# Attention in three steps a slot apart, low halves of the weight tiles on VectorE, low-rank products spread over one tile, and the forget sums as one key row

**Profiler page.** How to read it: one execution, slowest core, us unless ns; L and a number is a source line. 1 busy time by engine, 2 the same in 40 slices (tenths; PEclk the granted TensorE clock), 3 DMA queues, 4 the chain that set the end, 5 groups by cost and what they waited for, 6 DMA issues and landing times.

```text
span 1490.3 us, 35011 instructions
## 1 busy us (share of the span) xinstructions
PE 1412.6 (95%) x11507; PEld 1346.1 (90%) x11507; DVE 989.9 (66%) x2286; ACT 687.0 (46%) x1454; POOL 538.6 (36%) x675
## 2 busy tenths in 40 slices
PE   7989988987899999999999999999999999999996
PEld 5976777767799899999999999999999999999996
DVE  5434685576659999368888888875555555555555
ACT  3454633232334566654444444443544444454444
POOL 5122241221055999776666666663000000000000
PEclk9998999999999999999999999999999999999998
DMA  3361120001232444444344344344555555555552
GB/s 118 116 177 43 43 72 3 3 3 46 76 125 100 136 136 136 133 134 120 120 120 120 120 120 120 120 134 113 148 150 148 151 148 148 149 148 151 150 148 85
DMA packets 85098, 168.69 MB, mean 113 GB/s; under 512 B 9802, under 2 KB 11346, under 8 KB 84906
## 3 DMA queue, kind: packets, MB, share of 16 engines
q1 hardware_dynamic: 85034, 167.81, 37.7%
HBM read 164.80 MB, written 2.97 MB: 113 GB/s over the span
## 4 chain that ended last, share of the span: by engine, by line
PE 52%; POOL 22%; issue 13%; DVE 9%; ACT 3%; POOLq 1%; DMA 1%; ACTq 0%; SPq 0%; DVEq 0%
POOL hlo L566 22%; PE PS L951 14%; PE PS L953 14%; PE PS L952 14%; PE PS L1047 1%; POOLq L564 1%; PE PS L939 1%; DVE AR L1414 1%; PE PS L1207 1%; PE PS L1217 1%; PE PS L1308 1%; PE PS L946 1%; PE PS L1215 1%; DVE GSD L1572 1%; DVE TT L1414 1%
## 5 line engine op out<-in xcount | busy, mean ns | idle before, releaser
L566 POOL TENSOR_TENSOR hlo<-hraw,hhiq 128x256 fp32r<-128x256 f32 x512 | 398.6, 788 | 142.4 <-ACT hhiq L607 141.6
L951 PE MATMUL PS<-H1h,hhiq 128*128 128x320 f32 x1024 | 343.6, 336 | 11.6 <-POOL hlo L566 9.2
L607 ACT ACTIVATE hhiq<-hraw 128x256 fp32r<-128x256 f32 x512 | 212.4, 417 | 257.5 <-PE PS L953 230.4
L953 PE MATMUL PS<-H1h,hlo 128*128 128x320 f32 x1024 | 316.1, 309 | 0.0
L952 PE MATMUL PS<-H1l,hhiq 128*128 128x320 f32 x1024 | 315.8, 308 | 0.0
L953 PE MATMUL PS<-Wh,hlo 128*128 128x320 f32 x1016 | 314.7, 310 | 0.0
L951 PEld LDWEIGHTS PS<-H1h,hhiq 128*128 128x128 f32 x1024 | 194.2, 190 | 15.6 <-POOL hlo L566 8.1
L952 PEld LDWEIGHTS PS<-H1l,hhiq 128*128 128x128 f32 x1024 | 194.0, 189 | 0.0
L953 PEld LDWEIGHTS PS<-H1h,hlo 128*128 128x128 f32 x1024 | 192.9, 188 | 0.0
L953 PEld LDWEIGHTS PS<-Wh,hlo 128*128 128x128 f32 x1016 | 191.3, 188 | 0.0
L1807 DVE TENSOR_SCALAR oh<-iotak,pair 128x128 f32<-128x128 f32 x320 | 128.3, 401 | 54.0 <-PE PS L1341 43.8
(11 more groups left out here) (325 smaller groups left out, 2666.9 us busy)
## 6 DMA issues: line engine op xcount, KB each, us to landing
hraw<-in_uT SPq DMA_DIRECT2D x256, 256.0 KB, 2.6
hraw<-in_vE SPq DMA_DIRECT2D x254, 256.0 KB, 2.6
wraw<-in_wbig SPq DMA_DIRECT2D x50, 512.0 KB, 3.2
xin<-in_xT SPq DMA_DIRECT2D x4, 336.0 KB, 4.1
out_yT<-XF SPq DMA_DIRECT2D x4, 320.0 KB
ckx<-in_ckT SPq DMA_DIRECT2D x1, 1024.0 KB, 8.3
vs<-in_cv SPq DMA_DIRECT2D x1, 768.0 KB, 10.3
out_ko<-kx SPq DMA_DIRECT2D x1, 672.0 KB
```

Source lines behind the costliest of these rows:

```text
L566: nc.gpsimd.tensor_tensor(hlo[q // 2 % 4][:, cols_], hraw[q // 2 % 4][:, cols_], hhiq[q % 4][:].bitcast(F32), ALU.subtract).then_inc(s_hlo ...
L607: return nc.scalar.activation(out, in_, f, **kw)
L951: mm(out, whi_, xhi, start=start, stop=False)
L953: return mm(out, wlo_, xhi, start=False, stop=stop)
```

**Old kernel.**

| what | value |
|---|---|
| measured, median of 3 | 1493.52 us (1492.97 to 1495.9) |
| the profiled execution: time, span | 1492.05 us, 1490.3 us |
| mean granted clock of TensorE in it | 0.986 |
| busy in the span: PE, DVE, ACT, POOL | 1412.6, 989.9, 687.0, 538.6 us |
| first piece of the chain in the first RWKV tile (item 12) | at 85.31 us |
| first transpose of the recurrence in the chain | at 218.07 us |
| L534, POOL, wlo, 128x1024, x30 in the whole run | 75.6 us, mean 2522 ns |

**Reference program.**

```python
p = h @ w_in                       # 1024 -> 1792 (RWKV) + 1544 (FoX)
# RWKV vectors, before the recurrence
xm = prf + (prev - prf) * rwkv_mix
r, k, v, xw, xa, xg = jnp.split(xm, RWKV_SPLITS, axis=-1)
w = -jax.nn.softplus(-(rwkv_w0 + jnp.tanh(xw) @ rwkv_w2)) - 0.5
a = jax.nn.sigmoid(rwkv_a0 + xa @ rwkv_a2)
g = jax.nn.sigmoid(xg) @ rwkv_g2
kk = heads(k * rwkv_k_k)
kk = kk / jnp.maximum(jnp.linalg.norm(kk, axis=-1, keepdims=True), 1e-12)
k = heads(k * (1.0 + (a - 1.0) * rwkv_k_a))
# FoX attention, 8 heads of 64
c = jnp.swapaxes(jnp.cumsum(logf, axis=1), 1, 2)
s = jnp.einsum('bqhd,bkhd->bhqk', q, k) * scale
s = s + c[:, :, q_offset + start:k_end, None] - c[:, :, None, :k_end]
p = jax.nn.softmax(jnp.where(mask, s, -jnp.inf), axis=-1)
o = jnp.einsum('bhqk,bkhd->bqhd', p, v)
mix = concat(rwkv7(p_r), fox(p_f)) @ w_out
```

**Modification.**

- Attention is in three steps that lie further apart: scores in slot s, transposes of unit s - 2, values of unit s - 3. The probabilities have three buffers in place of two, and VectorE scales them one half tile later.
- The low halves of RWKV tiles 1 to 13 are computed on VectorE; GpSimd keeps items I_WO, I_WO + 1 and those of the query projection after the first.
- The eight low-rank products go in pairs behind the first four steps of tile 3.
- The forget sums are one row of the keys, filled by three DMAs, with a query row of -1, in place of eight rows that GpSimd computes.
- The loads of the cache move ahead, and the stores of K, V and the forget gates move behind the RWKV loads.
- VectorE's channel work of half steps 16 to 24 moves to 13 to 22. Three holds go (2, 13 and 10 products), and the one ahead of the recurrence goes from 30 to 10. The recurrence transposes a, b and k first and v later.

```diff
-KX = HD + H
+KX = HD + 1
-POOL_ITEMS = [*range(I_RW + 1, I_WO + 2), *range(I_WQ + 1, N_ITEMS)]
+POOL_ITEMS = [I_WO, I_WO + 1, *range(I_WQ + 1, N_ITEMS)]
...
-        pr = m.put("pr", [P, 2, KEYS])
+        pr = [m.put("pr0", [P, KEYS]), m.put("pr1", [P, KEYS])]
+        pr.append(at("pr2", [P, KEYS], m.pos + 2 * TC * 4))
...
# sync
-            sp.wait_ge(s_vev, 4)
...          (stores of vp, vs, kx, lf)
+                if i == I_K + 3:
+                    sp.wait_ge(s_logf, 2)
+                    sp.dma_start(kx[HD:KX, :, 0:TP], lf[:, 3, 0:TP]).then_inc(s_negc, 16)
+                    sp.dma_start(kx[HD:KX, :, TP:T],
+                                 lfs[:, 1, PAST:KEYS]).then_inc(s_negc, 16)
+                    sp.dma_start(ckx[HD:KX, :, :], lfs[:, 1, 0:PAST]).then_inc(s_negc, 16)
...
             for i in range(I_RW, I_WO):
                 load(i)
-                if i == I_RW + 3:
-                    sp.dma_start(ckx[0:HD, :, :], ckT).then_inc(s_cache, 16)
+                if i == I_RW:
+                    sp.dma_start(ckx[0:HD, 0:H // 2, :], ckT[:, 0:H // 2, :]).then_inc(s_cache, 16)
+                if i == I_RW + 1:
+                    sp.dma_start(ckx[0:HD, H // 2:H, :], ckT[:, H // 2:H, :]).then_inc(s_cache, 16)
+                if i == I_RW + 2:
                     sp.dma_start(vs[0:HD, 0, :], cv[0:HD, :]).then_inc(s_cache, 16)
                     sp.dma_start(vs[:, 1:4, :], cv[HD:PAST - HD, :].rearrange("(i p) c -> p i c", p=P)).then_inc(s_cache, 16)
+                if i == I_RW + 3:
                     sp.dma_start(vs[0:HD, 4, :], cv[PAST - HD:PAST, :]).then_inc(s_cache, 16)
+                    sp.wait_ge(s_vev, 4)
+                if 4 <= i - I_RW < NVB + 7:
+                    store(i - I_RW - 4)
...
# gpsimd
-            own(nc.gpsimd.memset(qx[HD:KX, :, :], 0.0))
-            select(qx[HD:KX, :, :], [[-1, H], [0, TQ]], ALU.not_equal, 0, 1, 1.0)
+            own(nc.gpsimd.memset(qx[HD:KX, :, :], -1.0))
...
-            pool.wait_ge(s_logf, 2)
-            pool.wait_ge(s_ln, KT)
-            for dst, src in ((kx[HD:KX, :, 0:TP], lf[:, 3, 0:TP]), (kx[HD:KX, :, TP:T], lfs[:, 1, PAST:KEYS]),
-                             (ckx[HD:KX, :, :], lfs[:, 1, 0:PAST])):
-                nc.gpsimd.tensor_scalar(dst, over(src, H), -1.0, 0.0, ALU.mult, ALU.add).then_inc(s_negc, 1)
...
-                if r + 1 < RW_TILES:
+                if I_RW + r + 1 in POOL_ITEMS and r + 1 < RW_TILES:
                     wlo_of(I_RW + r + 1)
...
# scalar: the sigmoid of tile 13 behind the eight of the low-rank products, the square roots
# of the norms in step 7 in place of 8, evictions of the transposes of s - 2 and values of s - 3
# tensor
             def attention(s):
                 if s < NU:
                     scores_of(s)
-                if 1 <= s <= NU:
-                    transposes_of(s - 1)
                 if 2 <= s < NU + 2:
-                    values_of(s - 2)
+                    transposes_of(s - 2)
+                if 3 <= s < NU + 3:
+                    values_of(s - 3)
...
-                if u >= 7 and u % 2 and (u - 7) // 2 < NJ:
-                    pe.wait_ge(s_n2m, (u - 7) // 2 + 1)
+                if u in range(6, 6 + 2 * NJ, 2):
+                    pe.wait_ge(s_n2m, (u - 6) // 2 + 1)
...
-            def channels(r):
-                if r == 2:
+            def low_rank(j):
+                if j == 0:
                     pe.wait_ge(s_tanh, 1)
-                    pe.wait_ge(s_oev, 2 * r)
-                    for j in range(NJ):
...
+            def within(r, k):
+
+                if r == 3 and k < NJ:
+                    low_rank(k)
+                if k != KT // 2:
+                    return
...
-                if i == I_K:
-                    hold(7, 2)
-                if i == I_K + 1:
-                    hold(7, 13)
-                if i == I_RW:
-                    hold(7, 10)
...
-            hold(5, 30)
+            hold(5, 10)
...
-                for k, src in enumerate(("v", "b", "k", "a")):
+                for k, src in enumerate("abk"):
+                    natural(k, src)
...          (the 32 products of s_A)
+                natural(3, "v")
...
# vector
-                if h == 16:
+                if h == 13:      # v_ = (AA - 1) * k_a
-                if h == 17:
+                if h == 15:      # BH = k * k_k * BH
-                if h == 18:
+                if h == 16:      # k = (v_ + 1) * k
-                if h == 19:
+                if h == 17:      # AR = -BH * AR
-                if h == 21:
+                if h == 18:      # BH = BH * AA
-                if h == 22:
+                if h == 19:      # BH = BH * LS
-                if h == 23:
+                if h == 21:      # r = r * r_k * k
-                if h == 24:
+                if h == 22:      # LS = k * LS, releases s_prep
...
                 if i >= I_RW:
+                    if i + 1 < I_WO and i > I_RW:
+                        wlo_of(i + 1)
                     if 2 * r < NU:
                         maxima(2 * r)
-                    if 2 * r < NU:
-                        probabilities(2 * r)
+                    if 1 <= 2 * r <= NU:
+                        probabilities(2 * r - 1)
                     channels(2 * r - 1)
+                    if i == I_RW:
+                        wlo_of(i + 1)
...
-                    if 2 * r + 1 < NU:
-                        probabilities(2 * r + 1)
+                    if 2 * r < NU:
+                        probabilities(2 * r)
                     dve.wait_ge(s_xm, r + 1)
                     channels(2 * r)
```

More of the change, by code:

```diff
@@ L256, in build @@
         vs = m.put("vs", [P, 5, H * HD])
-        pr = m.put("pr", [P, 2, KEYS])
+        pr = [m.put("pr0", [P, KEYS]), m.put("pr1", [P, KEYS])]
         pt = m.put("pt", [P, 2, 5 * P])
-        st = m.put("st", [P, 2, 4])
+        m.pos += 32
         att_end = m.pos
@@ L291, in build @@
         pb = m.put("pb", [P, 3, TC + 1])
+        pr.append(at("pr2", [P, KEYS], m.pos + 2 * TC * 4))
+        st = at("st", [P, 3, 4], m.pos + 2 * TC * 4 + KEYS * 4)
         BH = [m.put("BH0", [P, TC]), m.put("BH1", [P, TC]), at("BH2", [P, TC], w2s_at), at("BH3", [P, TC], ones8_at)]
@@ new lines, in store @@
+            def store(x):
+                if x < NVB:
+                    n = min(QB, TP - QB * x)
+                    sp.dma_start(vpo[QB * x:QB * x + n, :], vp[0:n, x, :]).then_inc(s_out, 16)
+                if x == NVB:
+                    sp.dma_start(vso, vs[HD:P, 4, :]).then_inc(s_out, 16)
+                if x == NVB + 1:
+                    sp.wait_ge(s_pev, K_ITEMS)
+                    sp.dma_start(ko, kx[0:HD, :, :]).then_inc(s_out, 16)
+                if x == NVB + 2:
+                    sp.wait_ge(s_logf, 1)
+                    sp.dma_start(lfo, lf[:, 2, :]).then_inc(s_out, 16)
@@ L520, in _ @@
             nc.gpsimd.sem_inc(s_const, 1)
-            pool.wait_ge(s_logf, 2)
-            pool.wait_ge(s_ln, KT)
-            for dst, src in ((kx[HD:KX, :, 0:TP], lf[:, 3, 0:TP]), (kx[HD:KX, :, TP:T], lfs[:, 1, PAST:KEYS]),
-                             (ckx[HD:KX, :, :], lfs[:, 1, 0:PAST])):
-                nc.gpsimd.tensor_scalar(dst, over(src, H), -1.0, 0.0, ALU.mult, ALU.add).then_inc(s_negc, 1)
-            pool.wait_ge(s_negc, 3)
+            pool.wait_ge(s_cols, 16)
             def wlo_of(i):
@@ L651, in attention @@
                     act.wait_ge(s_max, s + 1)
-                    if s >= 2:
-                        act.wait_ge(s_tr, s - 1)
+                    if s >= 3:
+                        act.wait_ge(s_tr, s - 2)
                     b = 2 if UNITS[s][0] == "s" else 2 + s % 2
-                    A(pr[0:rows, s % 2, 0:keys], flat(PS, 512 * b, keys)[0:rows], ACT.Exp,
-                      bias=st[0:rows, s % 2, 1:2], accum_out=st[0:rows, s % 2, 2:3]).then_inc(s_exp, 1)
-                if 1 <= s <= NU:
-                    u = s - 1
+                    A(pr[s % 3][0:rows, 0:keys], flat(PS, 512 * b, keys)[0:rows], ACT.Exp,
+                      bias=st[0:rows, s % 3, 1:2], accum_out=st[0:rows, s % 3, 2:3]).then_inc(s_exp, 1)
+                if 2 <= s < NU + 2:
+                    u = s - 2
                     rows, _, tiles = unit_shape(UNITS[u])
@@ L672, in attention @@
                     ins.then_inc(s_tev, 1)
-                if 2 <= s < NU + 2:
-                    u = s - 2
+                if 3 <= s < NU + 3:
+                    u = s - 3
                     kind, a, qb = UNITS[u]
@@ L708, in channels @@
                 if r == 2:
-                    act.wait_ge(s_xm, 2)
-                    A(xm[:, 13, :], xm[:, 13, :], ACT.Sigmoid).then_inc(s_tanh, 1)
                     for j in range(NJ):
@@ L715, in channels @@
                         A(AA[:, j, :], PS[:, 7, 0:TC], ACT.Sigmoid, bias=col("a0", j)).then_inc(s_loev, 1)
+                    act.wait_ge(s_xm, 2)
+                    A(xm[:, 13, :], xm[:, 13, :], ACT.Sigmoid).then_inc(s_tanh, 1)
```

(66 more changed lines are left out.)

**After the run.** The edit saved 1.4% of the run time.

The kernel after takes 1473.62 us (median of 4 runs, 1473.13 to 1475.04), the kernel before 1494.71 us in the same comparison: a ratio of 0.9859, 95% interval 0.9841 to 0.9877, or 21 us less. The range of 1464 to 1488 us held it.

What follows compares the result with a forecast made beforehand. TensorE bounds most of the first 218 us, VectorE the last 30 us of them. Savings of 3 + 2 + 5 + 9 less 2 us make 17 us, so 1476 us, range 1464 to 1488 us.

Steps and rivals of the forecast that it cites:

- the last 28 us: Nearly four tiles before the recurrence: TensorE needs 17 us; VectorE's steps ahead and GpSimd gone save about 9 us.
- The low half that took 4.30 us: Early VectorE low half, 1.24 us elsewhere: the difference was put down to GpSimd's forget rows beside it; 3 us saved.
- The holds among items 4 to 12: Removing 25 holds at 0.12 us each is 3 us, of which some hid a wait: 2 us saved.
- The block of low-rank products: Between the reduction and tile 3, 9.9 us: products need about 5; spreading them over tile 3 hides the rest, saving 5 us.
- What VectorE's low halves cost: RWKV tiles: 13 low halves, 16 us on VectorE, mostly hidden under TensorE; with cache loads competing, 2 us back.
- The stretch with the scans: First stretch with the scans, 5.61 us: stays a stall and gets longer by one low half of 1.24 us.
- The rival, VectorE bounding all slots and 1498 us: RWKV slots: low halves' 16 us land in full, tail gives only 5 us; about 1498 us, chance 0.08 for slower.

**Why the prediction was right.**

The prediction was 1476 us, and 1473.62 us were measured. Its sum was 17 us, and the traces differ by 17.07 us where the recurrence's products begin, the place up to which the change acts. That it came so near is in part luck: what it said of single terms holds in front and fails at the end, two errors of 4 us cancel, and some 4 us of the gain are TensorE's clock, which stood in no term. In what follows a slot is the place of one attention unit's scores in TensorE's program, two to an RWKV tile, and a hold is products that nobody reads.

**The main cause.** The gain has three sources, and they overlap. First, the change of order in the RWKV tiles as a whole: a kernel with all of it undone (low halves on GpSimd, low-rank products in a block, attention one slot apart, VectorE's steps and two of ScalarE's at their old places) and the rest kept took 1485.59 us, 12.0 us more than after. About half of that is the clock: TensorE ran at 1.2 GHz for 15.5 us between slot 5 and the recurrence, against none after, and the one execution of that kernel with a mean granted clock of 0.989, as in the profiled one after, took 1479.26 us, 5.6 more than after. The largest of the rest stands ahead of the recurrence: TensorE waits 4.4 us for VectorE's last product, and the stretch from slot 17 is 3.7 us longer. Second, the holds: put back alone they cost 8.2 us (1481.84 us), of which 4.5 are the 20 more products ahead of the recurrence. Third, GpSimd's forget products: put back beside VectorE they cost 3.5 us (1477.15 us). The sum of 23.7 us is above the 21 us of the whole; the end needs two of them at once, as the point on the last 28 us says.

**Whether the parts cover for each other.** Four parts of the new order undone alone took 1473.38, 1476.29, 1476.62 and 1474.68 us. Against after they cost 6.5 us in sum by the medians and 11.8 by the ratios to before, all together 12.0 and 13.0. The intervals of these ratios reach 2.5 to 4.3 us each way, so this doesn't show that the whole is more than its parts. Two places of the traces do. The slots 5 to 7 lost 5.3 us together and 1.0 at most singly, the clock being the difference, and the stretch ahead of the recurrence lost 3.7 together and at most 2.1 singly.

**The low half that took 4.30 us (3 us forecast).** Right, cause and size. It takes 1.24 us after, and 4.51 us when GpSimd's three products are put back beside it. Before and with the products put back it ended 1.1 us after the last of them, as if held back until they were done. The Trainium skill's "GPSIMD Engine Reference", Specifications, says that GpSimd's SBUF interfaces are shared with VectorE and contended for by its instructions with two SBUF inputs or in a 2-port mode. The trace agrees: products of two SBUF tiles went from 1064 to 550 ns when GpSimd's low halves left, and the product that reads PSUM stayed at 548 to 550 ns.

**The holds among items 4 to 12 (2 us forecast).** Not contradicted: with all holds back, slot 5 comes 1.2 us later, but kernels that are the same up to slot 5 differ there by up to 3 us, so the runs can't tell 1 us from 2.

**The block of low-rank products (5 us forecast).** The size was near, the mechanism was mostly another. Between the slots 5 and 7 the kernel gained 3.8 us (16.77 to 13.00). With only the block put back it lost 1.0 of them, and the clock stayed at 2.4 GHz through the block. Before, TensorE ran at 1.2 GHz from 110.5 to 117.3 us behind a wait of some 4 us, and from the block's first product to the next scores it took 9.02 us where the block alone takes 6.61. So the larger term, 2.4 us, is the clock, which the prediction didn't name though the windows of the trace before had it: 0.66 on average from 110 to 120 us. In the kernel with all tiles undone it was down again, and the loss in this place was 5.3 us. What tips it, I can't say for sure: the sigmoid of tile 13 (0.52 us) stands ahead of the block in both kernels whose clock fell there and behind it in the one whose clock stayed, and lengthens TensorE's wait by that; this was not run by itself. It may also be chance. Behind the scans the clock fell in the kernel with the holds back and not in the kernel after, with the same program and the same wait of 1.5 us.

**The last 28 us (9 us forecast).** This is the step that failed: "with VectorE's steps moved ahead and GpSimd no longer beside it, about 9 us go". The stretch from slot 17 gave 5.1 us (42.18 to 37.06), and neither reason brings it alone: with the steps late again it takes 37.19 us, with GpSimd's low halves back 35.57, with both 39.27. What the prediction overlooked is that TensorE had 30 holds ahead of the recurrence. Before, they ran from 209.86 to 216.7 us and were hidden, since VectorE was done at 217.9. Once VectorE is done early they are the path: with 30 of them and all else as after, the stretch takes 41.51 us, and with 10 of them and the RWKV tiles as before 40.79 us, with TensorE waiting 4.4 us for VectorE's last product. Either alone gives at most 1.4 us, the two together 5.1. Some 0.7 us of these belong to the later transposes of v: from the first transpose to the first products it is 1.87 us after (201.67 to 203.54) against 2.54 (218.07 to 220.61).

**What VectorE's low halves cost (2 us back forecast).** Of VectorE's 16 us more, little was paid by TensorE, but not nothing: it waits 0.9 us for a low half behind the first RWKV tile and 2.1 us ahead of the last, and with the low halves back on GpSimd the stretch from slot 17 is 1.5 us shorter. The stretch with the scans, said to grow, shrank: from slot 7 to slot 17 the kernel gained 2.1 us. It is tempting to give this to the scans, which take 3.51 us in place of 5.61 without GpSimd beside them. The runs say otherwise. Before, TensorE ran at 1.2 GHz from 134.4 to 137.8 us, and a fall of that length behind the scans cost 1.5 us (55.82 us for the stretch with it, 54.28 without, the same program there). With a fall in both and VectorE's steps late in both, GpSimd's low halves made the stretch only 0.3 us longer (56.10 against 55.77). So of the 4.1 us between the forecast, 2 us back, and the 2.1 us gained, some 1.5 are the clock, and by chance the 4.1 make up for what was missing of the 9. The rival, VectorE bounding all slots and 1498 us, found no support: with the low halves back on GpSimd the time was the same within 0.3 us.

**Beyond the sum.** The traces differ by 1.6 us more at the expert stage, and the medians by about 3 us more than the traces. As the expert stage alone takes from 533.9 to 538.6 us in the profiled executions, I leave these without a cause.

**What stays open.** The square roots of the norms, moved from step 8 to step 7, were put back only together with all else. After, TensorE waits 1.2 us ahead of slot 17, behind them; before and with all tiles undone it has no such wait there. How much of the 12 us is theirs was not measured. Nor was it measured what decides whether the clock falls behind a given wait.

**What to carry to other kernels.**

Before pricing a part that leads to a join, write down when each side is ready and what fills the time on the early side: holds that cost nothing under a longer partner become the path as soon as it is shortened, and both have to go together. Before a difference of 1 to 3 us in a stretch is given to an edit, compare the granted clock of that stretch in both traces, and when each execution came to its start: here a fall of the clock was worth 1.5 us, and equal programs came to the same slot up to 3 us apart. Where several changes each add slack ahead of the same waits, undo them all once as well as singly. A VectorE row of twice its usual mean ns is a question to GpSimd's timeline, not to VectorE's program.

**What the runs showed of the hardware that I had not expected.**

- How VectorE and GpSimd share: a low half of 1.24 us took 4.51 us while GpSimd computed three products on 8 partitions only (8 x 4096 and less), and ended 1.1 us after them. The few partitions did not make them harmless.
- ScalarE's high halves of 128 x 1024 took 1.05 us with and without GpSimd's low halves beside them: of the two it was VectorE alone that I saw slowed.
- TensorE fell to half clock, or didn't, behind nearly the same wait: 4.2 us from VectorE's maximum to the first low-rank product and then 0.50 for ten microseconds in one kernel, 3.7 us and 1.00 throughout the block in another. The price was 2.2 us in the block and 1.6 us behind it. Behind a wait of 1.5 us at the scans, with the same program, it fell in one execution (125.7 to 129.1 us) and not in two others.
- Holds of 25 products in front and 20 more ahead of the recurrence cost 8.2 us, with a mean granted clock of 0.990 against 0.989.
